# A second PSUM tile and a second gelu buffer for every other tile of the gMLP branch in the first iteration

## The chip, the cores and the metric

The kernel runs on all 8 NeuronCores of one Trainium2 chip. The 16384 tokens (2 sequences of 8192) are split into 8 parts of 2048; each core computes its part alone, with 32 tokens of the part before it as a halo for the causal convolution, and the weights are read by every core. The metric is the device time of the slowest core in microseconds (us).

## The reference

One encoder layer with two mixers beside each other, then a SwiGLU feed-forward and a final norm:

```python
D_MODEL = 1024; A_WIDTH = B_WIDTH = 512; GMLP_BLOCK = 128; A_HEADS = 4; CONV_WIDTH = 31; FFN_HIDDEN = 2816

xn = rms_norm(h, norm1_g)
z = xn @ w_in                                  # (tokens, 2048)
z_a, z_b = z[..., :1024], z[..., 1024:]
# gMLP on z_a, by blocks of 128 tokens
z_a = gelu(z_a);  u, v = split(z_a, 2)
v = layer_norm(v);  sg = einsum('hij,bnjhc->bnihc', masked w_s, v) + b_s
y_a = u * sg
# conformer convolution on z_b
a, g = split(z_b, 2);  y_b = silu(layer_norm(causal_depthwise_conv31(a * sigmoid(g)) + conv_b))
h = x + concat(y_a, y_b) @ w_out
h = h + swiglu(rms_norm(h, norm2_g));  y = rms_norm(h, final_norm_g)
```

## The kernel before, in words

A core's 2048 tokens are 16 tiles of 128 tokens, in 4 groups of 4. The text is a list of operations that a small recording layer (`Sched`) sorts into one queue for each engine, in the order in which the Python code calls them; it adds a semaphore wait wherever an operation reads or overwrites what another engine wrote or read. Nothing is reordered afterwards, so **the order of the calls is the order of each engine's queue**. The residual stream `xres`, 2048 x 1024 in float32, stays in SBUF for the whole program. All matrix products are bf16 with float32 sums in PSUM.

A first phase computes both mixers and the output projection, a second phase (from L700 on) the feed-forward. The first phase is a software pipeline of 5 iterations (`it`). In iteration `it` the gMLP branch works on group gY = it, the convolution and the output projection on group gZ = it - 1, and the norm, the transposes and the input product of the convolution branch (`zb_chunk`) on group gX = it + 1. The first iteration has no gZ. It therefore holds, for four tiles j = 0 to 3:

- `za_mm(0, j)` (L472): the gMLP input product of one tile, 16 matmuls of 128x512 on PE, 8 for the half v and then 8 for the half u, into the PSUM tile ZA.
- `gelu_ew(0, j)`: the gelu, by halves. ScalarE squares (L482), VectorE multiplies (L486), ScalarE takes the sigmoid (L490), VectorE multiplies (L493). It reads ZA and writes the SBUF tile gt, u in the left half and v in the right. L486 and L493 read ZA, so ZA is free for the next `za_mm` only after the last L493.
- `c_ln_sp(0, j)`: on VectorE the LayerNorm of v (L498, L499, seven small operations on a column, L508, L511); on PE the spatial product, 4 matmuls of 128x128 (L514) into P1; on VectorE the bias (L517) and the product with u (L519).
- `zb_chunk(0, j)`: 16 matmuls on PE (L447) into the pair PAG, a sigmoid on ScalarE (L452), a product on VectorE (L454).
- `make_dg(2)` and `make_dg(3)`, for j = 0 and 1: one VectorE operation each (L409) that writes the diagonal matrices of the convolution taps.

The prologue has already made the norm and the transposes of group 0. After the four tiles the iteration makes the transposes of group 1 (L424 on VectorE, L428 on PE, L433 on ScalarE) and then `zb_chunk` for group 1, whose odd chunks use the PSUM tile PO in place of PAG. From the second iteration on PO holds the output projection (`stage_F`), and the SBUF tile cT (four chunks of 128x512 float32) the result of the convolution (`conv_chunk`, L539). In the first iteration's tile loop both PO and cT are unused.

The calls of the tile loop before, as far as they concern the first iteration (L638 to L657):

```python
gelu_ew(gY, 0)                       # after za_mm(gY, 0)
for j in range(4):
    zb_chunk(0, j)
    if j < 3: za_mm(gY, j + 1)
    c_ln_sp(gY, j)
    if j < 2: make_dg(2 + j)
    if j < 3: gelu_ew(gY, j + 1)
```

Of the kernel before, what the change touches and what calls it, by code (L numbers as in the profile page):

```python
# [10 lines left out]
ALU = mybir.AluOpType  # L11
# [172 lines left out]
def build_program():  # L184
    nc = bass.Bass("TRN2", target_bir_lowering=False)
    S = Sched()
# [54 lines left out]
    with outer:  # L241
# [83 lines left out]
        with ph1:  # L325
# [139 lines left out]
                S.op("pool", lambda e: e.tensor_copy(out=hT[gb][:, :, 0:HALO], in_=hT[1 - gb][:, :, 512:512 + HALO]),  # L465
                     reads=r_hT[1 - gb], writes=[r_hTh[gb]])

            def za_mm(g, j):
                first = None
                for half in (1, 0):  # L470
                    for dc in range(8):
                        o = S.op("pe", lambda e, half=half, dc=dc: e.matmul(  # L472
                            ZA[:, half * 512:(half + 1) * 512], lhsT=xsT[:, dc, j * 128:(j + 1) * 128],
                            rhs=win[:, dc, half * 512:(half + 1) * 512], start=(dc == 0), stop=(dc == 7)),
                                 reads=[r_winA, r_xsT[j]], writes=[r_ZAh[half]])
                        first = first or o
                return first

            def gelu_ew(g, j):
                hv = [(gt[:, 512:1024], ZA[:, 512:1024], r_gtv, r_ZAh[1]), (gt[:, 0:512], ZA[:, 0:512], r_gtu, r_ZAh[0])]  # L480
                for (g_ap, z_ap, r_g, r_z) in hv:
                    S.op("act", lambda e, g_ap=g_ap, z_ap=z_ap: e.activation(out=g_ap, in_=z_ap, func=AF.Square,  # L482
                                                                             scale=float(np.sqrt(GELU_C))),
                         reads=[r_z], writes=[r_g])
                for (g_ap, z_ap, r_g, r_z) in hv:
                    S.op("dve", lambda e, g_ap=g_ap, z_ap=z_ap: e.scalar_tensor_tensor(  # L486
                        out=g_ap, in0=g_ap, scalar=1.0, in1=z_ap, op0=ALU.add, op1=ALU.mult),
                         reads=[r_g, r_z], writes=[r_g])
# [10 lines left out]
                S.op("dve", lambda e: e.bn_aggr(out=st_ap[:, 6:8], in_=st_ap[:, 0:6]), reads=[r_st], writes=[r_st])  # L499
                rsqrt_dve(st_ap[:, 7:8], r_st, LN_EPS, st_ap[:, 8:9], r_st, st_ap[:, 9:12], r_st, 1, iters=2)  # L500

            def c_ln_sp(g, j):
                t = 4 * g + j
                st_ap, r_st = lnv[t % 2]
                v = gt[:, 512:1024]
                u = gt[:, 0:512]
                ln_stats(v, r_gtv, st_ap, r_st)
                S.op("dve", lambda e: e.tensor_scalar(out=v, in0=v, scalar1=st_ap[:, 6:7], scalar2=st_ap[:, 8:9],  # L508
                                                      op0=ALU.subtract, op1=ALU.mult),
                     reads=[r_gtv, r_st], writes=[r_gtv])  # L510
                S.op("dve", lambda e: e.tensor_tensor(out=vng[:], in0=v, in1=gmg[:], op=ALU.mult),  # L511
                     reads=[r_gtv, r_gmg], writes=[r_vng])
                for h in range(4):
                    S.op("pe", lambda e, h=h: e.matmul(P1[:, 128 * h:128 * h + 128], lhsT=wsT[:, h, :],  # L514
                                                       rhs=vng[:, 128 * h:128 * h + 128], start=True, stop=True),
                         reads=[r_wsT, r_vng], writes=[r_P1])
                S.op("dve", lambda e: e.tensor_tensor(out=tsg, in0=P1[:], in1=bias_a[:], op=ALU.add),  # L517
                     reads=[r_P1, r_bias, r_gtv], writes=[r_gtv])
                S.op("dve", lambda e: e.tensor_tensor(out=ya[j][:], in0=tsg, in1=u, op=ALU.mult),  # L519
                     reads=[r_gtu, r_gtv], writes=[r_ya[j]])  # L520

            def c_yaT(g, j):
                for h in range(4):
# [106 lines left out]
            for it in range(NG + 1):  # L630
# [2 lines left out]
                gX = it + 1 if it + 1 < NG else None  # L633
                if gX is not None:
                    x_stats(gX)
                if gY is not None:
                    first = za_mm(gY, 0)
                    if gY == 0:  # L638
                        S.dma("pool", wout[:], wout_v, "wout", writes=[r_wout], after=[first])
                    if gY + 2 < NG:  # L640
                        load_x(gY + 2, after=[first])
                    gelu_ew(gY, 0)
                for j in range(4):
# [4 lines left out]
                    if gX is not None and it > 0:  # L648
                        xsT_tile(gX, j)
                    if gY is not None and j < 3:  # L650
                        za_mm(gY, j + 1)
                    if gY is not None:
                        c_ln_sp(gY, j)
                    if it == 0 and j < 2:
                        make_dg(2 + j)
                    if gY is not None and j < 3:
                        gelu_ew(gY, j + 1)  # L657
                if it == 0:
                    for j in range(4):
# [225 lines left out]
```

How the kernel before makes its waits and increments, by code:

```python
            def body(eng, ops=ops, e=e):  # L165
                for o in ops:
                    for key, val in o.waits:
                        eng.wait_ge(sems[key], val)
                    ins = o.fn(eng)
                    if o.is_dma:
                        ins.then_inc(sems["dma:" + o.semkey], 16)
                    elif o.needed:
                        ins.then_inc(sems[e], 1)
                mine = {}
                for o in ops:
                    if o.is_dma:
                        mine[o.semkey] = max(mine.get(o.semkey, 0), o.cum)
                for k, v in mine.items():
                    eng.wait_ge(sems["dma:" + k], self.dma_sems[k][-1][1])
```

## Time and profile before

| | us |
|---|---|
| median of 3 runs | 1017.1 (1016.87 to 1136.63) |
| the profiled execution, its own time | 1016.42 |
| its span, first to last instruction, on the slowest core (core 1) | 1014.9 |
| spans of the eight cores | 1011.4 to 1014.9 |
| PE busy | 823.9 (81%) |
| VectorE busy | 521.0 (51%) |
| ScalarE busy | 246.8 (24%) |
| mean granted clock of PE, by core | 0.927 to 0.932 of 2.4 GHz |

How to read it: PE is TensorE's matmuls, PEld its weight loads, DVE VectorE, ACT ScalarE, POOL GpSimd, SP SyncE. A row of a timeline gives the start in us from the start of the span, the time, the engine, the line of the kernel, the operation, out<-in with the shapes, the count of instructions that were put together, and in brackets the time that the engine was idle before it and whom it waited for. arena is the one SBUF tensor, PSALL the one PSUM tensor, so tiles are told apart by lines. Ends of matmuls are modelled, and a row of 16 overlaps the next by a little. PEclk is the granted clock as a share of 2.4 GHz; 0.5 is 1.2 GHz.

### The profile page before, as it was taken

Reading aid. Unit: us, or ns where it says so; the run is one execution under the profiler, and the core shown is the slowest. Engines: PE = TensorE matmul, PEld = TensorE weight load, DVE = VectorE, ACT = ScalarE, POOL = GpSimd, SP = SyncE. Lnnn points to the kernel's source line nnn. Section 1 sums busy time; section 2 is a strip of 40 time slices with the busy share of each in tenths; the row PEclk is TensorE's granted clock in tenths of the full one; section 3 lists DMA queues with packets and bytes.
Section 4 is the critical chain, followed back from the end, with each engine's and each line's share of the span. In section 5 each row is a group of like instructions: output and inputs, shape, how many; then the busy total and the mean of one; then the engine's idle time right before and its main releaser. Section 6 shows DMA issues by size and latency. Waiting matters only on the chain.

```text
span 1014.9 us, 11536 instructions; the slowest of 8 cores (1011.4 to 1014.9 us)
## 1 busy us (share of the span) xinstructions
PE 823.9 (81%) x3960; PEld 376.6 (37%) x3960; DVE 521.0 (51%) x916; ACT 246.8 (24%) x417; POOL 24.0 (2%) x34
## 2 busy tenths in 40 slices
PE   0266489787978985975799999999999999999880
PEld 0222234343433432432543444444444444444330
DVE  4377337655665566134735543434434344343675
ACT  1432143154325324223610011011010110111340
POOL 0000000000000001000000000000010000000000
PEclk9998599898989997979599999999999999999995
DMA  9980020000000035100000606033060230600224
GB/s 190 204 176 1 0 84 1 1 1 1 1 0 1 1 39 87 21 0 1 21 1 1 93 2 94 1 41 54 0 94 1 34 61 1 94 1 1 84 83 166
DMA packets 28378, 44.00 MB, mean 43 GB/s; under 512 B 896, under 2 KB 17408, under 8 KB 28320
## 3 DMA queue, kind: packets, MB, share of 16 engines
q0 software_dynamic: 22704, 23.59, 15.8%
q1 hardware_dynamic: 5616, 19.67, 5.8%
q8 instruction: 32, 0.52, 0.2%
q14 instruction: 26, 0.21, 0.1%
HBM read 58.46 MB, written 8.39 MB: 66 GB/s over the span
## 4 chain that ended last, share of the span: by engine, by line
PE 62%; DVE 19%; issue 8%; ACT 5%; DMA 4%; DVEq 1%; ACTq 0%; SPq 0%
PE PSALL L740 29%; PE PSALL L770 12%; PE PSALL L535 5%; PE PSALL L447 5%; PE PSALL L579 4%; DVE arena L774 4%; PE PSALL L472 4%; DMA arena<-x 2%; DVE arena L424 2%; DVE arena L584 1%; DVE arena L792 1%; DMA y<-arena 1%; ACT arena L565 1%; PE PSALL L428 1%; DVE arena L716 1%
## 5 line engine op out<-in xcount | busy, mean ns | idle before, releaser
L740 PE MATMUL PSALL<-arena 128*128 128x512 bf16 x1408 | 310.3, 380 | 0.0
L740 PEld LDWEIGHTS PSALL<-arena 128*128 128x128 bf16 x1408 | 138.1, 98 | 166.9 <-issue 1.7
L770 PE MATMUL PSALL<-arena 128*128 128x512 bf16 x704 | 166.9, 384 | 16.4 <-DVE arena L774 15.5
L747 DVE TENSOR_TENSOR arena<-arena,PSALL 128x512 bf16<-128x512 f32 x88 | 60.5, 688 | 221.8 <-PE PSALL L740 215.2
L774 DVE TENSOR_TENSOR arena<-arena,PSALL 128x1024 f32<-128x1024 f32 x128 | 154.5, 1220 | 31.8 <-PE PSALL L770 26.8
L745 ACT ACTIVATE arena<-PSALL 128x512 f32<-128x512 f32 x88 | 52.5, 597 | 387.5 <-PE PSALL L740 387.5
L535 PE MATMUL PSALL<-arena 128*128 128x512 bf16 x496 | 109.4, 379 | 0.0
L770 PEld LDWEIGHTS PSALL<-arena 128*128 128x128 bf16 x704 | 65.3, 98 | 113.0 <-issue 46.4
L472 PE MATMUL PSALL<-arena 128*128 128x512 bf16 x256 | 67.1, 422 | 13.1 <-DVE arena L493 10.8
L447 PE MATMUL PSALL<-arena 128*128 128x512 bf16 (+1 forms) x320 | 66.2, 364 | 8.6 <-DVE arena L454 7.4
L579 PE MATMUL PSALL<-arena 128*128 128x512 bf16 x256 | 65.2, 413 | 9.3 <-DVE arena L584 9.3
L535 PEld LDWEIGHTS PSALL<-arena 128*128 128x128 bf16 x496 | 47.7, 97 | 56.8
L428 PE MATMUL PSALL<-arena 128*128 128x128 bf16 (+1 forms) x136 | 13.7, 262 | 52.8 <-DVE arena L424 52.8
L472 PEld LDWEIGHTS PSALL<-arena 128*128 128x128 bf16 x256 | 26.8, 107 | 48.7 <-issue 26.9
L447 PEld LDWEIGHTS PSALL<-arena 128*128 128x128 bf16 x320 | 28.3, 104 | 42.0 <-issue 18.2
L579 PEld LDWEIGHTS PSALL<-arena 128*128 128x128 bf16 x256 | 26.0, 105 | 43.0 <-issue 20.7
L565 ACT ACTIVATE arena<-PSALL,arena 128x128 f32<-128x128 bf16 x64 | 29.2, 457 | 24.8 <-PE PSALL L561 20.0
L482 ACT ACTIVATE arena<-PSALL 128x512 f32<-128x512 f32 x32 | 17.5, 594 | 68.1 <-DVE arena L519 66.0
L428 PEld LDWEIGHTS PSALL<-arena 128*128 128x128 bf16 (+1 forms) x136 | 10.5, 118 | 58.0 <-issue 58.0
L584 DVE TENSOR_TENSOR arena<-arena,PSALL 128x1024 f32<-128x1024 f32 x16 | 19.5, 1217 | 21.2 <-PE PSALL L579 19.6
L586 ACT ACTIVATE arena<-arena 128x1024 bf16<-128x1024 f32 x16 | 16.9, 1057 | 46.7 <-DVE arena L584 46.7
L720 PE MATMUL PSALL<-arena 128*128 128x128 bf16 x128 | 15.9, 306 | 14.1 <-DVE arena L716 13.0
(65 smaller groups left out, 525.7 us busy)
## 6 DMA issues: line engine op xcount, KB each, us to landing
arena<-x SPq DMA_DIRECT2D x4, 2048.0 KB, 17.0
y<-arena SPq DMA_DIRECT2D x16, 512.0 KB, 2.7
arena<-w_gate POOLq DMA_DIRECT2D x6, 768.0 KB, 8.3
arena<-w_up POOLq DMA_DIRECT2D x6, 768.0 KB, 7.1
arena<-w_down POOLq DMA_DIRECT2D x6, 768.0 KB, 6.8
arena<-w_in POOLq DMA_DIRECT2D x2, 2048.0 KB, 38.5
arena<-w_out POOLq DMA_DIRECT2D x1, 2048.0 KB, 22.9
arena<-rows SPq DMA_DIRECT2D x3, 512.0 KB, 3.6
```

The costliest lines, as they stand in the source:

```text
L428: S.op("pe", lambda e, dc=dc: e.transpose(out=Pb[:, dc * 128:dc * 128 + npart], in_=xs[0:npart, dc * 128:(dc + 1) * 128], identity=identb[ ...
L447: S.op("pe", lambda e, pt=pt, c0=c0, dc=dc: e.matmul(pt[:, 0:ncols], lhsT=win[:, dc, c0:c0 + 128], rhs=rhs_fn(dc), start=(dc == 0), stop=( ...
L472: o = S.op("pe", lambda e, half=half, dc=dc: e.matmul(ZA[:, half * 512:(half + 1) * 512], lhsT=xsT[:, dc, j * 128:(j + 1) * 128], rhs=win[ ...
L535: S.op("pe", lambda e, tap=tap: e.matmul(pc[:], lhsT=dg[:, k * CW + tap, :], rhs=hT[gb][:, k, 2 + tap:2 + tap + 512], start=(tap == 0), st ...
L565: S.op("act", lambda e, k=k: e.activation(out=tb[:, k, :], in_=P0b[:, 128 * k:128 * k + 128], func=AF.Identity, scale=cpk[:, C_LG + k:C_LG ...
L579: S.op("pe", lambda e, half=half, ec=ec: e.matmul(PO[:, half * 512:(half + 1) * 512], lhsT=(yTa[j][:, ec, :] if ec < 4 else yTb[tbi][:, ec ...
L584: S.op("dve", lambda e: e.tensor_tensor(out=xres[:, t, :], in0=xres[:, t, :], in1=PO[:], op=ALU.add), reads=[r_x[t], r_PO, r_PO2], writes= ...
L740: S.op("pe", lambda e, wt=wt, pt=pt, dc=dc, c=c: e.matmul(pt[:], lhsT=wt[:, dc, c * 128:(c + 1) * 128], rhs=hnT[:, dc, gi * 512:(gi + 1) * ...
L745: S.op("act", lambda e, pg_t=pg_t, sl_t=sl_t: e.activation(out=sl_t[:], in_=pg_t[:], func=AF.Silu), reads=[r_pg], writes=[r_sl_t])
L747: S.op("dve", lambda e, pu_t=pu_t, sl_t=sl_t, c=c: e.tensor_tensor(out=actT[ab][:, c, :], in0=sl_t[:], in1=pu_t[:], op=ALU.mult), reads=[r ...
L770: S.op("pe", lambda e, half=half, c=c, db=db, j=j: e.matmul(PD[db][:, half * 512:(half + 1) * 512], lhsT=actT[ab][:, c, j * 128:(j + 1) * ...
L774: S.op("dve", lambda e, t=t, db=db: e.tensor_tensor(out=xres[:, t, :], in0=xres[:, t, :], in1=PD[db][:], op=ALU.add), reads=[r_x[t], r_PD[ ...
```

## The change

Odd tiles of the first iteration get their own buffers: `za_mm` writes PO in place of ZA, and the gelu writes chunk 0 (u) and chunk 1 (v) of cT in place of gt. Even tiles, and all tiles of later iterations, keep ZA and gt. `zg_sel(alt)` names the set. The second part of the change is in the tile loop: in the first iteration `gelu_ew(gY, j + 1)` is called right after `za_mm(gY, j + 1)`, ahead of `c_ln_sp(gY, j)` and `make_dg`; in later iterations it stays behind them.

```diff
+            def zg_sel(alt):
+                if alt:
+                    return PO, [r_PO, r_PO2], cT[:, 0, :], cT[:, 1, :], r_cT[0], r_cT[1]
+                return ZA, r_ZAh, gt[:, 0:512], gt[:, 512:1024], r_gtu, r_gtv
...
-            def gelu_ew(g, j):
-                hv = [(gt[:, 512:1024], ZA[:, 512:1024], r_gtv, r_ZAh[1]), (gt[:, 0:512], ZA[:, 0:512], r_gtu, r_ZAh[0])]
+            def gelu_ew(g, j, alt=False):
+                Z, r_Zh, G_u, G_v, r_gu, r_gv = zg_sel(alt)
+                hv = [(G_v, Z[:, 512:1024], r_gv, r_Zh[1]), (G_u, Z[:, 0:512], r_gu, r_Zh[0])]
...
+                A = (lambda jj: it == 0 and jj % 2 == 1)
...
                     if gY is not None and j < 3:
-                        za_mm(gY, j + 1)
+                        za_mm(gY, j + 1, alt=A(j + 1))
+                    if gY is not None and j < 3 and it == 0:
+                        gelu_ew(gY, j + 1, alt=A(j + 1))
                     if gY is not None:
-                        c_ln_sp(gY, j)
+                        c_ln_sp(gY, j, alt=A(j))
                     if it == 0 and j < 2:
                         make_dg(2 + j)
-                    if gY is not None and j < 3:
+                    if gY is not None and j < 3 and it > 0:
                         gelu_ew(gY, j + 1)
```

`za_mm` and `c_ln_sp` take the buffers from `zg_sel` in the same way; their operations are otherwise unchanged. Line numbers behind L467 grow by 6 to 10: L472 of before is L478 of the changed kernel, L486 and L493 of before are its L493 and L500, L498 is L505, L511 is L518, L514 is L521.

PE, ScalarE, GpSimd and SyncE have the same operations in the same order as before. VectorE's order changes. The first place is tile 0 of the first iteration. Before, it reads gelu of tile 0 (L486, L493), the product of zb (L454), and then the LayerNorm of tile 0 from L498 on:

```order
L486 SCALAR_TENSOR_TENSOR arena<-arena,PSALL 128x512 x2
L493 TENSOR_TENSOR arena<-arena,PSALL 128x512 x2
L454 TENSOR_TENSOR arena<-PSALL,arena 128x512
L498 BN_STATS arena<-arena 128x6
L499 BN_AGGR arena<-arena 128x2
```

In the changed kernel the same place on VectorE reads as follows, with L493 and L500 the gelu, and L505 the start of the LayerNorm of tile 0:

```order
L493 SCALAR_TENSOR_TENSOR arena<-arena,PSALL 128x512 x2
L500 TENSOR_TENSOR arena<-arena,PSALL 128x512 x2
L454 TENSOR_TENSOR arena<-PSALL,arena 128x512
L493 SCALAR_TENSOR_TENSOR arena<-arena,PSALL 128x512 x2
L500 TENSOR_TENSOR arena<-arena,PSALL 128x512 x2
L505 BN_STATS arena<-arena 128x6
L506 BN_AGGR arena<-arena 128x2
```

The four operations of the gelu of tile 1 have come between L454 and the LayerNorm of tile 0.

The second place is VectorE around the first `make_dg` (L409), between tile 0 and tile 1. Before:

```order
L517 TENSOR_TENSOR arena<-PSALL,arena 128x512
L519 TENSOR_TENSOR arena<-arena 128x512
L409 TENSOR_TENSOR arena<-arena 128x3968
L486 SCALAR_TENSOR_TENSOR arena<-arena,PSALL 128x512 x2
L493 TENSOR_TENSOR arena<-arena,PSALL 128x512 x2
L454 TENSOR_TENSOR arena<-PSALL,arena 128x512
L498 BN_STATS arena<-arena 128x6
```

And in the changed kernel, where L524 and L526 stand for L517 and L519:

```order
L524 TENSOR_TENSOR arena<-PSALL,arena 128x512
L526 TENSOR_TENSOR arena<-arena 128x512
L409 TENSOR_TENSOR arena<-arena 128x3968
L454 TENSOR_TENSOR arena<-PSALL,arena 128x512
L493 SCALAR_TENSOR_TENSOR arena<-arena,PSALL 128x512 x2
L500 TENSOR_TENSOR arena<-arena,PSALL 128x512 x2
L505 BN_STATS arena<-arena 128x6
```

Behind L409 stood the gelu of tile 1, and now stand the product of zb of chunk 1 and the gelu of tile 2.

## Rows read from the trace of the kernel before

**Rows 1.** The page's costliest groups: line, operation, count | busy, mean ns | idle before, releaser.

```profile
L472 PE MATMUL PSALL<-arena 128*128 128x512 bf16 x256 | 67.1, 422 | 13.1 <-DVE arena L493 10.8
```

**Rows 2.** Timeline of PE, first iteration: start, us, operation, count [idle before <-releaser].

```profile
50.29 5.31 PE L472 MATMUL PSALL<-arena 128*128 128x512 bf16 x16 [2.32 <-DMA arena<-w_in]
55.43 3.62 PE L447 MATMUL PSALL<-arena 128*128 128x512 bf16 x16
60.67 3.61 PE L472 MATMUL PSALL<-arena 128*128 128x512 bf16 x16 [1.62 <-DVE arena L493]
66.17 0.38 PE L514 MATMUL PSALL<-arena 128*128 128x128 bf16 x4 [1.89 <-DVE arena L511]
66.39 3.62 PE L447 MATMUL PSALL<-arena 128*128 128x512 bf16 x16
74.61 5.09 PE L472 MATMUL PSALL<-arena 128*128 128x512 bf16 x16 [4.60 <-DVE arena L493]
80.50 0.38 PE L514 MATMUL PSALL<-arena 128*128 128x128 bf16 x4 [0.79 <-DVE arena L511]
...
88.94 6.45 PE L472 MATMUL PSALL<-arena 128*128 128x512 bf16 x16 [4.60 <-DVE arena L493]
95.22 0.39 PE L514 MATMUL PSALL<-arena 128*128 128x128 bf16 x4
95.45 3.62 PE L447 MATMUL PSALL<-arena 128*128 128x512 bf16 x16
105.86 0.58 PE L514 MATMUL PSALL<-arena 128*128 128x128 bf16 x4 [6.79 <-DVE arena L511]
```

**Rows 3.** Timeline of all engines, tile 0 and the start of tile 1.

```profile
55.69 0.60 ACT L482 ACTIVATE arena<-PSALL 128x512 f32<-128x512 f32 x1 [1.09 <-PE PSALL L472]
...
58.32 1.28 DVE L486 SCALAR_TENSOR_TENSOR arena<-arena,PSALL 128x512 f32<-128x512 f32 x2
59.10 1.23 ACT L490 ACTIVATE arena<-arena 128x512 f32<-128x512 f32 x2 [2.81 <-DVE arena L486]
59.83 1.28 DVE L493 TENSOR_TENSOR arena<-arena,PSALL 128x512 f32<-128x512 f32 x2 [0.23 <-ACT arena L490]
60.23 0.58 ACT L452 ACTIVATE arena<-PSALL 128x512 f32<-128x512 f32 x1
...
61.03 0.68 DVE L454 TENSOR_TENSOR arena<-PSALL,arena 128x512 bf16<-128x512 f32 x1
61.63 0.68 DVE L498 BATCH_NORM_STATS2 arena<-arena 128x6 f32<-128x512 f32 x1
...
65.33 0.69 DVE L511 TENSOR_TENSOR arena<-arena 128x512 bf16<-128x512 f32 x1
...
68.07 4.28 DVE L409 TENSOR_TENSOR arena<-arena 128x3968 bf16<-128x3968 f32 x1
68.25 1.08 ACT L482 ACTIVATE arena<-PSALL 128x512 f32<-128x512 f32 x2 [7.43 <-DVE arena L519]
72.27 1.28 DVE L486 SCALAR_TENSOR_TENSOR arena<-arena,PSALL 128x512 f32<-128x512 f32 x2
```

**Rows 4.** Stretches of time: length, busy PE, PEld, DVE, ACT, POOL; PEclk, DMA share, GB/s.

```profile
74.00:78.00 4.00, 3.39 (x9) 1.26 (x10) 3.13 (x9) 0.76 (x2) 0.00 (x0) 0.57 0.00 0
78.00:84.00 6.00, 5.21 (x28) 2.31 (x26) 4.68 (x8) 1.08 (x2) 0.00 (x0) 1.00 0.00 1
...
88.00:94.00 6.00, 5.06 (x12) 1.80 (x13) 4.82 (x14) 1.08 (x3) 0.00 (x0) 0.50 0.01 3
94.00:100.00 6.00, 5.07 (x25) 2.19 (x23) 3.46 (x6) 2.30 (x5) 0.00 (x0) 0.94 0.00 0
100.00:106.00 6.00, 0.14 (x2) 0.17 (x3) 4.64 (x14) 0.50 (x2) 0.29 (x1) 0.63 0.00 0
```

**Rows 5.** Waits of PE after 119.5 us: us in total, times, longest (first and last of 14).

```profile
PE PSALL L770 <- DVE arena L774: 15.5, 33, 3.0
...
PE PSALL L561 <- ACT arena L569: 0.3, 1, 0.3
```

More of the change, by code:

```diff
@@ L466, in halo_copy, with za_mm @@
                      reads=r_hT[1 - gb], writes=[r_hTh[gb]])
-            def za_mm(g, j):
+            def zg_sel(alt):
+                if alt:
+                    return PO, [r_PO, r_PO2], cT[:, 0, :], cT[:, 1, :], r_cT[0], r_cT[1]
+                return ZA, r_ZAh, gt[:, 0:512], gt[:, 512:1024], r_gtu, r_gtv
+            def za_mm(g, j, alt=False):
+                Z, r_Zh, _, _, _, _ = zg_sel(alt)
                 first = None
@@ L472, in za_mm @@
                         o = S.op("pe", lambda e, half=half, dc=dc: e.matmul(
-                            ZA[:, half * 512:(half + 1) * 512], lhsT=xsT[:, dc, j * 128:(j + 1) * 128],
+                            Z[:, half * 512:(half + 1) * 512], lhsT=xsT[:, dc, j * 128:(j + 1) * 128],
                             rhs=win[:, dc, half * 512:(half + 1) * 512], start=(dc == 0), stop=(dc == 7)),
-                                 reads=[r_winA, r_xsT[j]], writes=[r_ZAh[half]])
+                                 reads=[r_winA, r_xsT[j]], writes=[r_Zh[half]])
                         first = first or o
                 return first
-            def gelu_ew(g, j):
-                hv = [(gt[:, 512:1024], ZA[:, 512:1024], r_gtv, r_ZAh[1]), (gt[:, 0:512], ZA[:, 0:512], r_gtu, r_ZAh[0])]
+            def gelu_ew(g, j, alt=False):
+                Z, r_Zh, G_u, G_v, r_gu, r_gv = zg_sel(alt)
+                hv = [(G_v, Z[:, 512:1024], r_gv, r_Zh[1]), (G_u, Z[:, 0:512], r_gu, r_Zh[0])]
                 for (g_ap, z_ap, r_g, r_z) in hv:
@@ L500, in ln_stats, with c_ln_sp @@
                 rsqrt_dve(st_ap[:, 7:8], r_st, LN_EPS, st_ap[:, 8:9], r_st, st_ap[:, 9:12], r_st, 1, iters=2)
-            def c_ln_sp(g, j):
+            def c_ln_sp(g, j, alt=False):
                 t = 4 * g + j
                 st_ap, r_st = lnv[t % 2]
-                v = gt[:, 512:1024]
-                u = gt[:, 0:512]
-                ln_stats(v, r_gtv, st_ap, r_st)
+                _, _, u, v, r_gu, r_gv = zg_sel(alt)
+                tsg_ = v
+                ln_stats(v, r_gv, st_ap, r_st)
                 S.op("dve", lambda e: e.tensor_scalar(out=v, in0=v, scalar1=st_ap[:, 6:7], scalar2=st_ap[:, 8:9],
                                                       op0=ALU.subtract, op1=ALU.mult),
-                     reads=[r_gtv, r_st], writes=[r_gtv])
+                     reads=[r_gv, r_st], writes=[r_gv])
                 S.op("dve", lambda e: e.tensor_tensor(out=vng[:], in0=v, in1=gmg[:], op=ALU.mult),
-                     reads=[r_gtv, r_gmg], writes=[r_vng])
+                     reads=[r_gv, r_gmg], writes=[r_vng])
                 for h in range(4):
@@ L516, in c_ln_sp @@
                          reads=[r_wsT, r_vng], writes=[r_P1])
[L517 to L520, printed above, removed]
+                S.op("dve", lambda e: e.tensor_tensor(out=tsg_, in0=P1[:], in1=bias_a[:], op=ALU.add),
+                     reads=[r_P1, r_bias, r_gv], writes=[r_gv])
+                S.op("dve", lambda e: e.tensor_tensor(out=ya[j][:], in0=tsg_, in1=u, op=ALU.mult),
+                     reads=[r_gu, r_gv], writes=[r_ya[j]])
             def c_yaT(g, j):
```

## The prediction

> **What bounds the kernel now.** I looked at the cores first: all eight lie between 1011.4 and 1014.9 us, so one trace, that of the slowest core, stands for all. The change touches one stretch, the first iteration of the main loop, from 50.29 us (the first gMLP matmul) to about 106 us. The list of costly groups says why somebody would look there: the gMLP input matmuls, L472, wait 10.8 us for L493, the last operation of the gelu [rows 1]. The PE timeline puts that wait wholly into this iteration: 1.62, 4.60 and 4.60 us before the groups that start at 60.67, 74.61 and 88.94 [rows 2]. These are the waits of tiles 1, 2 and 3 for the one PSUM tile ZA. A second wait stands in the same rows, that of the spatial matmuls (L514) for L511, the end of the LayerNorm: 1.89, 0.79 and 6.79 us. So I read the stretch as a loop whose mark is the start of L514: 66.17, 80.50, 95.22, 105.86. What sits between two marks is read from the timeline of all engines [rows 3].
>
> There the pace-setter of before is VectorE, not the buffer alone. After L514 of tile 0 come L517, L519 and then the 4.28 us of L409 (the conv diagonals, from 68.07); the squares of tile 1 are done on ScalarE by 69.33, but L486 of tile 1 starts only at 72.27, since it stands behind L409 in VectorE's order [rows 3]. VectorE does not overtake.
>
> **The change part by part.** Two edits go together. Odd tiles get their own PSUM (PO) and their own gelu memory (cT), so L472 of tile j+1 needs not wait for the gelu of tile j. And in this iteration the gelu of tile j+1 is written ahead of the LayerNorm of tile j, so its VectorE operations now stand before L498 of tile j. The orders of PE and ScalarE keep their rows; only VectorE's moves. That second edit is where I expect the time to go: L498 to L511 of tile j now wait behind four operations that need the matmuls of tile j+1, and PE needs L511 for L514, behind which zb of the next chunk is queued on PE.
>
> Step 1, tile 0. zb of chunk 0 still starts at 55.43 and takes 3.62 [rows 2]. A group directly behind another starts about 0.17 before the modelled end of the first (55.60 against 55.43), so the gMLP matmuls of tile 1 start at 58.88 instead of 60.67 and end at 62.50: a gain of 1.8 us on PE. Then comes the gelu of the u half, one operation after another: 0.09 to the square and 0.60 for it (55.60, 55.69), 0.10 handover, 0.68 for one L486 (a pair takes 1.28, of which 0.60 is the distance between two), 0.10, 0.62 for one sigmoid (half of 1.23), 0.10, and 0.60 until VectorE takes what stands behind L493 [rows 3]. That is 2.89 us, and L498 of tile 0 starts at 65.39, not at 61.63. From L498 to L514 it is 61.63 to 66.17, 4.54 us [rows 2, 3]. So L514 of tile 0 starts at 69.93 instead of 66.17: **3.76 us later**.
>
> Step 2, the two full periods. After L514: 0.22 to the next zb (66.17 to 66.39), 3.45 to the next gMLP group (3.62 less 0.17), 3.62 for that, 2.89 of gelu, 4.54 of LayerNorm: 14.72 us at full clock, all in series on one path. Before, two periods took 66.17 to 95.22, 29.05 us. Two of the new ones take 29.44: **0.39 us more**. L409 costs nothing here: it ends 6.18 us after L514 (68.07 + 4.28 less 66.17), zb's product and L486 of the v half follow by 7.4, and the u half is squared only at about 8.0. If that cover were gone, at most 4.28 us per period would come back, twice.
>
> Step 3, the last tile. Before: 95.22 to 105.86, 10.64 us. Now its gelu is done early; on the path lie 0.22, zb 3.62, 0.09, its sigmoid 0.58 and 0.22 (60.23 to 61.03), 0.60 for L454 (which stands ahead of L498), 4.54: 9.87 us, **0.77 us less**.
>
> At full clock the sum is 3.76 + 0.39 - 0.77 = 3.38 us slower.
>
> Step 4, the clock of TensorE. Here the trace of before shows the level on both sides, though not for the new gaps. In the gaps of 1.62 and 1.89 us the clock stayed at 2.4 GHz and the groups behind took 3.61 and 3.62. Across the gaps of 4.60 it went to 1.2 GHz: the granted clock is 0.57 in 74 to 78 us and 0.50 in 88 to 94, and the groups behind took 5.09 and 6.45 us; it is 1.00 in 78 to 84 and 0.94 in 94 to 100, and in the last gap 0.63 [rows 2, 4]. In the new order PE idles from the end of the gMLP matmuls to L514, 2.89 + 4.54 = 7.43 us, three times, longer than the gaps that cost the clock before (the last gap of before, 6.79, also did). So zb of chunks 1, 2 and 3 each starts at 1.2 GHz, and unlike before nothing beside it hides that: before, a slow group of tile 2 was still covered by VectorE up to 0.79 us [rows 2]. Price of one slow start: from nothing (clock held) over 5.09 - 3.62 = 1.47 and 5.31 - 3.62 = 1.69 to 6.45 - 3.62 = 2.83; the mean of the three seen is 2.0, which I take. L514 itself takes 0.58 instead of 0.38 where the clock is low (105.86), so 0.2 more each. Three times: **6.6 us**, between 0 and 9.1.
>
> Nothing further: PO and cT are next used after 119 us, long after their last reader here, and the rest of the kernel is moved as a whole. From 119.5 us on PE has no wait for a DMA among its 14 kinds of wait (the longest, 15.5 us, is for VectorE), so no transfer with a time of its own absorbs a delay [rows 5].
>
> Sum: 3.38 + 6.6 = 10.0 us. The profiled execution took 1016.42 us (span 1014.9), so **1026.4 us**. The median of the runs, 1017.1, lies 0.7 above that execution, which I leave inside the range.
>
> **The rivals.**
> A is the forecast.
> B, the clock holds through the gaps: 1016.4 + 3.4 = 1019.8 us. Against it: each gap of 4.60 lost the clock.
> C, the other side, faster: the waits for ZA go (10.8 us) and nothing takes their place, 1016.4 - 10.8 = 1005.6. It decides at one place: L514 of tile 0 would have to start no later than 66.17. For it speaks only that L472 is the group with the visible wait; against it, that L498 of tile 0 now stands behind a gelu that needs matmuls ending at 62.50, and that VectorE was seen not to overtake (L486 behind L409).
> D, much slower: the alternation never lets the clock come back, and six groups in series (gMLP of tiles 1 to 3, zb of chunks 1 to 3) each run as the slowest one seen, 6.45 us: 6 x 2.83 + 0.6 + 3.4 = 21.0 more, 1037.4. Against it: the clock was back at 1.00 in 78 to 84 after a slow start, and a busy stretch of the new order has two groups in a row. The Trainium skill, "TensorE: Matmul & The Clock Gate", section "A second HAM failure mode: psum-queue depth-cycling", speaks on this side: a kernel that cycled through PSUM banks every iteration idled often enough between groups that the clock swung, and lost its gain between bursts. By that rule the swing itself is to be expected, as in A; its full price is D; the trace of before shows the swing with one PSUM tile already.
> E, nothing to be seen: later stages absorb it, 1017. Against it stands that PE waits for no transfer afterwards. The same page, section "HAM oscillation — how this bites in real kernels", reports that double-buffering PSUM brought a kernel no further gain; by that the result would be E, and no row here shows such a test.
>
> **How the numbers follow.** A 0.78, B 0.10, C 0.03, D 0.03, E 0.06. A measurement of this kernel tells about 2%, 20 us, from no change. Only D reaches that on the slow side, and no case on the fast side but a larger C (0.01): within 2% is 0.96, slower 0.03, faster 0.01. The range goes from B, 1019.8, rounded down to 1019.5, to A with three of the worst slow starts, 1016.4 + 3.4 + 9.1 = 1028.9, plus the 0.7 of the median and about 1 us for the slowest of eight cores: 1031.
>
> **What would show it.** Right: L514 starts near 69.9, 86, 103 and 114 us; PE's wait for L493 before L472 is gone, and the wait for L511 before L514 grows from 9.5 us (1.89, 0.79, 6.79) to about 28 (three times 7.4, and 5 to 6 for the last); zb groups at 5 to 6.5 us with a granted clock near 0.5 behind each gap; the transposes and all that follows moved by one amount. Wrong: L498 of tile 0 starting before L493 of tile 1 has ended; zb groups at 3.62 (B); gMLP groups behind them also slow (D); or a wait after 119 us that shrinks by what the first stage lost (E).

## The result and the profile after

The changed kernel is slower: a median of 1028.31 us against 1016.67 us for the kernel before on the same chip, a ratio of 1.0115 with a 95% interval of 1.0103 to 1.0128. The forecast was 1026.4 us, in a range of 1019.5 to 1031. The profiled execution took 1027.71 us; its slowest core is core 0, with a span of 1026.2 us (cores 1020.7 to 1026.2), against 1014.9 us before, 11.3 us more. Some executions, of both kernels and of the experiments, had one die at a lower clock throughout; all ratios leave these out, the medians do not, and of buf_dg_late two executions are left, too few for a ratio.

First the page's costliest groups, the three that PE runs in the first iteration (line, operation, count | busy us, mean ns | idle before, releaser):

```profile
L447 PE MATMUL PSALL<-arena 128*128 128x512 bf16 (+1 forms) x320 | 70.8, 382 | 8.6 <-DVE arena L454 7.4
...
L478 PE MATMUL PSALL<-arena 128*128 128x512 bf16 x256 | 62.3, 400 | 3.7 <-DMA arena<-w_in 3.7
...
L521 PE MATMUL PSALL<-arena 128*128 128x128 bf16 x64 | 7.4, 249 | 39.4 <-DVE arena L518 39.0
```

The input matmuls of the gMLP branch (now L478) have lost the wait that [rows 1] showed: 10.8 us for VectorE before, none now; only the 3.7 us for the weights from memory are left. Their busy time has fallen from 67.1 to 62.3 us. A reader who stops here would expect a faster kernel. The spatial matmuls (L521) show where the wait went: 39.0 us for L518 over the whole run, and 28.6 us of it, in four waits, lie between 45 and 130 us. And L447, the zb matmuls, are busy for 70.8 us where they took 66.2.

The timeline of PE through the first iteration, on core 0, answers to [rows 2] (start, us, operation, count, idle before and releaser):

```profile
50.93 6.20 PE L478 MATMUL PSALL<-arena 128*128 128x512 bf16 x16 [3.67 <-DMA arena<-w_in]
56.96 3.62 PE L447 MATMUL PSALL<-arena 128*128 128x512 bf16 x16
60.42 3.62 PE L478 MATMUL PSALL<-arena 128*128 128x512 bf16 x16
71.56 0.58 PE L521 MATMUL PSALL<-arena 128*128 128x128 bf16 x4 [7.53 <-DVE arena L518]
71.94 5.96 PE L447 MATMUL PSALL<-arena 128*128 128x512 bf16 x16
77.74 3.62 PE L478 MATMUL PSALL<-arena 128*128 128x512 bf16 x16
88.89 0.58 PE L521 MATMUL PSALL<-arena 128*128 128x128 bf16 x4 [7.53 <-DVE arena L518]
89.26 5.83 PE L447 MATMUL PSALL<-arena 128*128 128x512 bf16 x16
94.93 3.62 PE L478 MATMUL PSALL<-arena 128*128 128x512 bf16 x16
106.08 0.58 PE L521 MATMUL PSALL<-arena 128*128 128x128 bf16 x4 [7.54 <-DVE arena L518]
106.46 5.77 PE L447 MATMUL PSALL<-arena 128*128 128x512 bf16 x16
118.23 0.58 PE L521 MATMUL PSALL<-arena 128*128 128x128 bf16 x4 [6.00 <-DVE arena L518]
```

The mark of the loop, L521, stands at 71.56, 88.89, 106.08 and 118.23, where it stood at 66.17, 80.50, 95.22 and 105.86. PE runs zb and the next input group without a break and then stands still for 7.5 us. Apart from the first input group (6.20), which stands behind a wait for its weights, all the slow groups are zb now (5.96, 5.83, 5.77), and the input groups behind them are fast (3.62); before, zb was fast and two of the input groups were slow.

The timeline of all engines, the u half of tile 1 and the way to the spatial matmul of tile 0, answers to [rows 3] (here L489 is the square, L493 and L500 the products, L497 the sigmoid, L505 to L518 the LayerNorm):

```profile
64.13 0.60 ACT L489 ACTIVATE arena<-PSALL 128x512 f32<-128x512 f32 x1 [1.13 <-PE PSALL L478]
...
64.90 0.69 DVE L493 SCALAR_TENSOR_TENSOR arena<-arena,PSALL 128x512 f32<-128x512 f32 x1 [1.04 <-ACT arena L489]
...
66.41 0.69 DVE L500 TENSOR_TENSOR arena<-arena,PSALL 128x512 f32<-128x512 f32 x1 [0.23 <-ACT arena L497]
67.02 0.69 DVE L505 BATCH_NORM_STATS2 arena<-arena 128x6 f32<-128x512 f32 x1
...
73.66 4.29 DVE L409 TENSOR_TENSOR arena<-arena 128x3968 bf16<-128x3968 f32 x1
...
78.00 0.60 ACT L452 ACTIVATE arena<-PSALL 128x512 f32<-128x512 f32 x1 [11.69 <-PE PSALL L447]
```

This is the chain of step 1. The input matmuls of tile 1 end at 64.04; square, product, sigmoid, product follow, one engine after the other, and L505, the LayerNorm of tile 0, gets VectorE only at 67.02, though its input had been ready since the gelu of tile 0 ended at 60.24. Below it, L409 runs from 73.66 to 77.95 and zb's sigmoid starts at 78.00: it lies beside zb (71.94 to 77.90), as step 2 had it.

The clock, in stretches of 4 us, answers to [rows 4] (length, busy PE, PEld, DVE, ACT, POOL, then PEclk, DMA share, GB/s):

```profile
66.00:70.00 4.00, 0.00 (x0) 0.00 (x0) 2.88 (x11) 0.31 (x1) 0.00 (x0) 0.55 1.10 172
...
78.00:82.00 4.00, 3.35 (x16) 1.33 (x14) 1.38 (x2) 1.74 (x4) 0.00 (x0) 1.00 0.00 0
...
86.00:90.00 4.00, 1.11 (x6) 0.71 (x7) 2.51 (x8) 0.00 (x0) 0.00 (x0) 0.50 0.00 0
...
94.00:98.00 4.00, 4.00 (x21) 1.81 (x19) 2.21 (x3) 1.20 (x2) 0.00 (x0) 1.00 0.00 0
```

The granted clock is 0.55 in the gap, with PE idle, is 1.00 again in 78 to 82 us, is 0.50 around the end of the next gap, and 1.00 in 94 to 98.

### The profile page after: what moved, and what is told of

Read it like the earlier page. It is cut to its first block, busy times and chain, and to the rows that moved or that the text cites. A ratio compares the mean times of both kernels' runs of the same rounds, so it can differ in the third digit from the quotient of the medians.

```text
span 1026.2 us, 11526 instructions; the slowest of 8 cores (1020.7 to 1026.2 us)
## 1 busy us (share of the span) xinstructions
PE 826.8 (81%) x3960; PEld 378.4 (37%) x3960; DVE 522.0 (51%) x916; ACT 247.3 (24%) x417; POOL 24.0 (2%) x34
## 4 chain that ended last, share of the span: by engine, by line
PE 64%; DVE 18%; issue 7%; DMA 6%; ACT 4%; DVEq 1%; ACTq 0%; POOL 0%; SPq 0%; POOLq 0%
PE PSALL L750 28%; PE PSALL L780 12%; PE PSALL L447 7%; PE PSALL L542 5%; PE PSALL L586 5%; DMA arena<-w_in 5%; DVE arena L784 4%; PE PSALL L478 4%; DVE arena L591 1%; DVE arena L424 1%; DMA y<-arena 1%; DVE arena L726 1%; DVE arena L505 1%; PE PSALL L730 1%; ACT arena L572 1%
## 5 line engine op out<-in xcount | busy, mean ns | idle before, releaser
L780 PE MATMUL PSALL<-arena 128*128 128x512 bf16 x704 | 166.8, 384 | 15.6 <-DVE arena L784 14.7
L447 PE MATMUL PSALL<-arena 128*128 128x512 bf16 (+1 forms) x320 | 70.8, 382 | 8.6 <-DVE arena L454 7.4
L478 PE MATMUL PSALL<-arena 128*128 128x512 bf16 x256 | 62.3, 400 | 3.7 <-DMA arena<-w_in 3.7
L447 PEld LDWEIGHTS PSALL<-arena 128*128 128x128 bf16 x320 | 29.8, 109 | 45.3 <-issue 24.2
L521 PE MATMUL PSALL<-arena 128*128 128x128 bf16 x64 | 7.4, 249 | 39.4 <-DVE arena L518 39.0
L478 PEld LDWEIGHTS PSALL<-arena 128*128 128x128 bf16 x256 | 25.8, 102 | 35.0 <-issue 9.7
L452 ACT ACTIVATE arena<-PSALL 128x512 f32<-128x512 f32 (+1 forms) x20 | 10.4, 518 | 88.1 <-PE PSALL L447 84.1
L489 ACT ACTIVATE arena<-PSALL 128x512 f32<-128x512 f32 x32 | 17.9, 594 | 53.9 <-DVE arena L526 42.8
## 6 DMA issues: line engine op xcount, KB each, us to landing
arena<-w_in POOLq DMA_DIRECT2D x2, 2048.0 KB, 39.7
```

The costliest lines, as they stand in the source:

```text
L447: S.op("pe", lambda e, pt=pt, c0=c0, dc=dc: e.matmul(pt[:, 0:ncols], lhsT=win[:, dc, c0:c0 + 128], rhs=rhs_fn(dc), start=(dc == 0), stop=( ...
L478: o = S.op("pe", lambda e, half=half, dc=dc: e.matmul(Z[:, half * 512:(half + 1) * 512], lhsT=xsT[:, dc, j * 128:(j + 1) * 128], rhs=win[: ...
L780: S.op("pe", lambda e, half=half, c=c, db=db, j=j: e.matmul(PD[db][:, half * 512:(half + 1) * 512], lhsT=actT[ab][:, c, j * 128:(j + 1) * ...
```

## The experiments

Nine kernels were run, in three sets on one chip each set. The ratios, to the kernel before on the same chip:

| kernel | second buffers | gelu ahead of the LayerNorm | L409 moved | extra matmuls | median us | ratio, 95% interval |
|---|---|---|---|---|---|---|
| changed kernel | yes | yes | | | 1028.31 | 1.0115, 1.0103 to 1.0128 |
| buf_only | yes | | | | 1016.26 | 1.0006, 0.9996 to 1.0016 |
| order_only | | yes | | | 1029.67 | 1.0139, 1.0117 to 1.0161 |
| after_dg_late | yes | yes | yes | | 1028.05 | 1.0119, 1.0100 to 1.0139 |
| after_filler | yes | yes | | in the gaps | 1021.75 | 1.0059, 1.0039 to 1.0079 |
| before_dg_late | | | yes | | 1010.89 | 0.9947, 0.9929 to 0.9965 |
| buf_dg_late | yes | | yes | | see below | |
| buf_only_warm | yes | | | in the gaps | 1015.56 | 0.9993, 0.9983 to 1.0004 |
| buf_dg_warm | yes | | yes | in the gaps | 1007.03 | 0.9906, 0.9891 to 0.9921 |
| buf_dg_warm_tail | yes | | yes | gaps and tail | 1003.34 | 0.9877, 0.9860 to 0.9895 |

**The two halves of the change apart.** The second buffers alone, with the gelu call back at its old place:

```diff
-                    if gY is not None and j < 3 and it == 0:
-                        gelu_ew(gY, j + 1, alt=A(j + 1))
                     if gY is not None:
                         c_ln_sp(gY, j, alt=A(j))
...
-                    if gY is not None and j < 3 and it > 0:
-                        gelu_ew(gY, j + 1)
+                    if gY is not None and j < 3:
+                        gelu_ew(gY, j + 1, alt=A(j + 1))
```

> The changed kernel with the old place of the gelu call: odd tiles use PO and cT, but the gelu of tile j+1 is again written behind the LayerNorm of tile j. Order theory (the loss comes from the gelu's place in VectorE's queue): the loss is gone. The starts of the spatial matmuls keep the distances of before, 14.33 us for the first period, since VectorE with L409 still sets them; the second period shrinks from 14.72 to about 14.3 and the last from 10.64 to about 9.9, because the input matmuls of tile 3 and the squares are done early. Time about 1015 us, 1.6 below before. Buffer theory (alternating PSUM tiles swing the clock and cost the time, whatever the order): most of the 11.6 us stays, 1024 us or more.

Measured: 1016.26 us, ratio 1.0006, so the loss is gone and the order theory holds; but of the 1.6 us that I had expected to win, nothing is there. The PE timeline of its slowest core, core 3:

```profile
66.90 0.59 PE L521 MATMUL PSALL<-arena 128*128 128x128 bf16 x4 [4.84 <-DVE arena L518]
67.28 5.48 PE L447 MATMUL PSALL<-arena 128*128 128x512 bf16 x16
...
81.42 0.59 PE L521 MATMUL PSALL<-arena 128*128 128x128 bf16 x4 [5.21 <-DVE arena L518]
```

The input matmuls are done early, as meant (those of tile 2 run from 72.59 to 76.21), and the next L521 still waits for VectorE. So the idle time gathers in one gap of 4.8 to 5.3 us, and the zb group behind it starts slowly (5.48 for 3.62). The first two periods are 14.52 and 14.15 us, about as expected, and the last is 11.19 instead of 9.9. The other cores have gaps of 2.5 to 7.0 us at these places, a last zb of 5.30 to 6.11 us and a last period of 11.5 to 12.5; from the first L521 to the last they take 40.2 to 41.2 us, where the cores of the kernel before take 38.9 to 39.7, and behind it 905.7 to 906.5 against 906.8 to 909.0, which was not taken apart. With the single buffer the gap stood ahead of the input group, whose slow start VectorE covered; with two it stands ahead of zb, and in the last period, where no L409 covers it, that counts.

The new order alone, on the single buffers:

```diff
-                A = (lambda jj: it == 0 and jj % 2 == 1)
+                A = (lambda jj: False)
```

> The changed kernel without the second buffers: all tiles use ZA and gt, and in the first iteration the gelu of tile j+1 is written ahead of the LayerNorm of tile j as in the changed kernel. Tiles 0 to 2 of the first group are therefore gated with the gelu of the tile behind them; the work is the same. Order theory: as slow as the changed kernel or up to 1.8 us slower, 1028 to 1030 us, since only the input matmuls of tile 1 wait for ZA (up to 1.8 us); spatial matmuls wait about 7.5 us behind each input group of tiles 1 to 3. Buffer theory: back to about 1017 us, as no second PSUM tile is used.

Measured: 1029.67 us, ratio 1.0139. All of the loss comes with the order, and the buffers make it smaller, if anything. (This kernel leaves out what keeps the gelu of a tile until it has been used, so it serves for its time alone.) PE on its slowest core:

```profile
61.83 5.30 PE L478 MATMUL PSALL<-arena 128*128 128x512 bf16 x16 [3.65 <-DVE arena L500]
74.72 0.58 PE L521 MATMUL PSALL<-arena 128*128 128x128 bf16 x4 [7.58 <-DVE arena L518]
75.09 6.06 PE L447 MATMUL PSALL<-arena 128*128 128x512 bf16 x16
```

The wait for ZA, 3.65 us ahead of the input matmuls of tile 1, is back, longer than the 1.8 expected (the other cores have from none to 2.75), and the wait ahead of L521 is 7.5 to 7.6 us with or without second buffers. The buffer theory of the clock falls here too: zb takes 6.06 us though one PSUM tile serves all the input matmuls.

**Does L409 cost anything in the changed kernel?**

```diff
-                    if it == 0 and j < 2:
-                        make_dg(2 + j)
...
                         zb_chunk(gX, j, alt=(gZ is None and j % 2 == 1))
+                    if it == 0 and j in (2, 3):
+                        make_dg(j)
```

> The changed kernel with the two L409 operations of the tile loop moved behind the third and fourth zb chunk of the next group, where VectorE waits. Order theory: L409 lay beside the matmuls of zb and the input product, so the time is that of the changed kernel, 1028 us within 1.5, and the distances of the spatial matmuls stay near 17.2 us. Rival (VectorE's load in the loop, with L409 ahead of zb's product, sets the pace in the changed kernel too): 4.3 us less for each of two periods, about 1020 us.

Measured: 1028.05 us, ratio 1.0119 against 1.0115. Nothing is won. VectorE on its slowest core:

```profile
71.37 0.69 DVE L526 TENSOR_TENSOR arena<-arena 128x512 bf16<-128x512 f32 x1
76.50 0.69 DVE L454 TENSOR_TENSOR arena<-PSALL,arena 128x512 bf16<-128x512 f32 x1 [4.44 <-ACT arena L452]
```

Where L409 stood, between L526 and zb's product L454, VectorE now waits 4.44 us for ScalarE, which waits for zb.

**The price of the clock.** The changed kernel with matmuls that nobody reads in the gaps:

```diff
                         gelu_ew(gY, j + 1, alt=A(j + 1))
+                        for _ in range(30):
+                            S.op("pe", lambda e: e.matmul(P0[:], lhsT=xsT[:, 0, 0:128], rhs=win[:, 0, 0:512],
+                                                          start=True, stop=True),
+                                 reads=[r_winA, r_xsT[0]], writes=[r_P0])
```

> The changed kernel with 30 more matmuls of 128x512 behind the input matmuls of tiles 1, 2 and 3, into the free PSUM tile P0, which nobody reads: 30 x 0.216 = 6.5 us of work in each gap of 7.5 us. Clock theory: the clock stays at 2.4 GHz, the three zb groups behind the gaps take 3.62 instead of about 5.8 us and the spatial matmuls 0.38 instead of 0.58, so about 6.6 to 7.2 us are won: 1021 to 1022 us, and the periods fall from 17.2 to about 14.8 us. If the slow zb groups have another cause than the idle gap (the bank that they write, or what VectorE and ScalarE do beside them), they stay at 5.8 us and the time at 1028 us or above.

Measured: 1021.75 us, ratio 1.0059, 6.0 us above the kernel before, where the changed kernel's 1.0115 is 11.7 us: 5.7 us are won, of the 6.6 that step 4 had. PE on its slowest core, where L663 is the filling:

```profile
62.65 6.64 PE L663 MATMUL PSALL<-arena 128*128 128x512 bf16 x29
70.35 0.38 PE L521 MATMUL PSALL<-arena 128*128 128x128 bf16 x4 [1.06 <-DVE arena L518]
70.57 3.62 PE L447 MATMUL PSALL<-arena 128*128 128x512 bf16 x16
...
85.17 0.38 PE L521 MATMUL PSALL<-arena 128*128 128x128 bf16 x4 [1.06 <-DVE arena L518]
```

zb takes 3.62 us again, on all eight cores and behind each of the three gaps, L521 0.38, and a period is 14.82 us (70.35 to 85.17) where step 2 had 14.72 at full clock. From the first input matmul to the last L521 this core takes 51.04 to 109.84, 58.80 us, against 50.29 to 105.86, 55.57 us, before: 3.2 us more, and the sum at full clock was 3.38.

**What does pace the kernel before?** Its two L409 moved as in the diff above, and nothing else:

> The kernel before with its two L409 operations of the tile loop moved behind the third and fourth zb chunk of the next group, nothing else. Order theory: in the kernel before VectorE sets the pace and L409 stands ahead of the gelu of the next tile, so each of two periods falls from 14.3 and 14.7 us to that of the last one, 10.6 us, which holds no L409: about 7.8 us less, 1009 us. Buffer theory (the wait of the input matmuls for ZA sets the pace): that wait stays and the time too, 1015 to 1017 us.

Measured: 1010.89 us, ratio 0.9947, by which 5.4 us are won of the 7.8 expected. The wait for ZA was not the limit; VectorE's queue was. PE on its slowest core, core 6, and then on core 5 of the same execution:

```profile
67.03 0.38 PE L514 MATMUL PSALL<-arena 128*128 128x128 bf16 x4 [0.41 <-DVE arena L511]
...
72.15 3.61 PE L472 MATMUL PSALL<-arena 128*128 128x512 bf16 x16 [1.28 <-DVE arena L493]
77.87 0.38 PE L514 MATMUL PSALL<-arena 128*128 128x128 bf16 x4 [2.11 <-DVE arena L511]
78.09 5.30 PE L447 MATMUL PSALL<-arena 128*128 128x512 bf16 x15
```

```profile
76.28 0.38 PE L514 MATMUL PSALL<-arena 128*128 128x128 bf16 x4 [2.11 <-DVE arena L511]
76.50 3.62 PE L447 MATMUL PSALL<-arena 128*128 128x512 bf16 x16
```

The first period is 10.84 us, near the 10.6 expected, but the second 11.52: behind gaps of 1.28 and 2.11 us zb takes 5.30 on core 6 and 3.62 on core 5, and the granted clock from 78 to 80 us is 0.55 on core 6 and 1.00 on core 5. That is 0.9 of what did not come. Another 0.9 is that the first L514 of core 6 starts at 67.03 instead of 66.17. And the 14.7 us of the second period, from which the 7.8 were worked out, is that of core 1; on six of the eight cores of the kernel before it is 13.95 to 13.98.

The two cores had not come to that zb alike: ahead of the input matmuls of tile 1 PE had idled 2.93 us on core 6, which then ran them in 5.10 us, and 0.52 us on core 5. The four cores that had idled 1.36 us or more there (0, 2, 4 and 6) all lost the clock at this zb, and the four with 0.77 or less all kept it. That is one execution, and not a shown cause.

Second buffers with L409 moved, the gelu at its old place:

> Second buffers (PO and cT for odd tiles), the gelu at its old place behind the LayerNorm, and the two L409 operations moved as in the kernel above. Order theory: with L409 gone from the queue the second buffers come to count: the squares of tile j+1 are done before L519 of tile j, L486 follows at once, and a period falls to about 9.9 us: about 10 us less than before, 1006 to 1007 us, 2 us less than with the move alone. Rival (the buffers bring nothing, or swing the clock): as with the move alone, 1009 us, or more.

Measured: 1011.62 and 1010.38 us, no better than with the move alone; the 1006 to 1007 expected did not come. The spans of the cores in the profiled execution run from 999.7 to 1010.1 us. The fastest, core 2, and then the slowest, core 4:

```profile
64.74 0.38 PE L521 MATMUL PSALL<-arena 128*128 128x128 bf16 x4 [2.98 <-DVE arena L518]
...
74.74 0.38 PE L521 MATMUL PSALL<-arena 128*128 128x128 bf16 x4 [2.71 <-DVE arena L518]
...
84.57 0.38 PE L521 MATMUL PSALL<-arena 128*128 128x128 bf16 x4 [2.54 <-DVE arena L518]
```

```profile
67.04 0.58 PE L521 MATMUL PSALL<-arena 128*128 128x128 bf16 x4 [6.10 <-DVE arena L518]
67.42 6.19 PE L447 MATMUL PSALL<-arena 128*128 128x512 bf16 x16
```

Core 2 keeps the clock, and its periods are 10.00 and 9.83 us, those that were expected. Core 4 has a gap of 6.10 us ahead of its first L521, loses the clock, and pays 6.19 us for zb. Cores 1, 5, 6 and 7 also lost it behind gaps of 2.49 to 2.71 us (zb 4.86 to 4.98). But not all that parts the cores is the clock. VectorE on core 2, and then on core 4:

```profile
51.15 0.27 DVE L616 MEMSET arena<- 64x256 f32 x1 [2.98 <-DMA arena<-wsn]
```

```profile
53.45 0.27 DVE L616 MEMSET arena<- 64x256 f32 x1 [4.70 <-DMA arena<-wsn]
```

Before VectorE can start on tile 0 it waits for the spatial weights (wsn) from memory. On core 4 it starts 2.30 us later than on core 2, and the first L521 stands 2.30 us later (67.04 against 64.74). Of the 10.4 us between the two spans these are 2.30, the slow starts in the first two periods 4.24 (12.74 and 11.33 us against 10.00 and 9.83), and 3.86 lie behind the last L521 and were not taken apart. The slowest of eight cores is what is measured. So the gaps were filled, here and with the buffers alone. One helper serves the last three kernels:

```diff
+            def keep_warm(n, ps_ap, r_ps):
+                for _ in range(n):
+                    S.op("pe", lambda e: e.matmul(ps_ap, lhsT=win[:, 0, 0:128], rhs=win[:, 0, 0:512],
+                                                  start=True, stop=True),
+                         reads=[r_winA], writes=[r_ps])
...
                         za_mm(gY, j + 1, alt=A(j + 1))
+                    if it == 0 and j < 3:
+                        keep_warm((18, 18, 18)[j], P0[:], r_P0)
```

> The kernel with second buffers and the gelu at its old place, plus 18 matmuls of 128x512 that nobody reads behind the input matmuls of tiles 1, 2 and 3 (3.9 us in gaps of about 5 us). Theory: without them the buffers bring PE's input matmuls forward, the idle time gathers in one gap of 4.8 to 5.3 us ahead of each spatial matmul, and the slow start then falls on zb, which is on the path; that took back the 1.6 us that I had expected of the buffers alone. With the clock held, the zb groups take 3.62 us, the last period falls from 11.2 to about 9.9, and the time is about 1.5 us under before, ratio near 0.9985. Rival (the buffers are worth nothing here, whatever the clock): ratio 1.000 or above.

Measured: 1015.56 us, ratio 0.9993 with an interval of 0.9983 to 1.0004. That leans to the theory's side and doesn't settle it: no change lies inside. Its slowest core, core 2, and then core 0:

```profile
66.06 0.69 DVE L524 TENSOR_TENSOR arena<-arena 128x512 bf16<-128x512 f32 x1
68.13 0.39 PE L527 MATMUL PSALL<-arena 128*128 128x128 bf16 x4
...
96.41 0.38 PE L527 MATMUL PSALL<-arena 128*128 128x128 bf16 x4 [2.77 <-DVE arena L524]
96.63 3.62 PE L447 MATMUL PSALL<-arena 128*128 128x512 bf16 x16
```

```profile
95.97 0.38 PE L527 MATMUL PSALL<-arena 128*128 128x128 bf16 x4 [2.77 <-DVE arena L524]
96.19 5.30 PE L447 MATMUL PSALL<-arena 128*128 128x512 bf16 x16
```

Core 2 kept the clock to the last zb, and is the only one that did: core 0 lost it there behind the same gap of 2.77 us, and the six others lost it one tile earlier, behind 3.15 us (zb 5.25 to 5.30), at no cost, since VectorE sets that period (14.0 us with the clock or without). So the clock was not held throughout, and yet the last period is 9.84 us on seven cores, and on these the way from the first spatial matmul to the last is 38.1 to 38.2 us, where the cores of the kernel before take 38.9 to 39.7: inside the loop 0.7 to 1.6 us are won. They are lost ahead of it. The first L527 shows no wait for VectorE; it starts 2.07 us after L524, where the next one, which does wait, starts 0.84 after its own. The first 18 matmuls lasted 1.23 us too long on this core and five others (0.7 and 0.4 on the last two), and delayed what they were to serve.

With L409 moved, and 14, 8 and 8 matmuls:

> Second buffers, the gelu at its old place, L409 moved behind the loop, plus 14, 8 and 8 matmuls that nobody reads behind the input matmuls of tiles 1, 2 and 3. Theory: the slowest core of the version without them lost the clock in the gaps, a core that kept it had periods of 10.0, 9.8 and 9.8 us and a span of 999.7; with the gaps filled all cores come near that: slowest core 1001 to 1004 us, time 1003 to 1005 us, 6 to 7 us less than with L409 moved alone. Rival (cores differ by something else, such as when the input weights land): no change, 1010 to 1011 us.

Measured: 1007.03 us, ratio 0.9906, about 4 us under the move alone, where 6 to 7 were expected. The three periods on its slowest core, core 0, are 10.0, 9.8 and 9.8 us, as on six of the other cores (core 3 lost the clock once). What is left lies outside the loop, and the rival is right in part: the fastest core, core 7, has the same periods and a span of 999.4 us, 6.3 less than core 0. Of these, 2.6 are the spatial weights (VectorE's L622 starts at 53.66 on core 0 and 51.03 on core 7, the first L527 at 67.25 and 64.63), and 3.7 lie behind the last L527, 1.1 of them in the group of 48 zb matmuls behind the iteration (13.02 us for 11.93). This last part the next kernel fills too:

```diff
                         zb_chunk(0, j)
+                    if it == 0 and j == 3:
+                        keep_warm(24, ZA[:, 0:512], r_ZAh[0])
...
                     for j in range(4):
+                        keep_warm(10 if j == 0 else 6, ZA[:, 0:512], r_ZAh[0])
                         xsT_tile(gX, j, alt=(j % 2 == 1))
+                    keep_warm(4, ZA[:, 0:512], r_ZAh[0])
```

> As the kernel above, with 24 more such matmuls behind zb of the last tile, 10 behind the last spatial matmul and 4 to 6 around each of the four transposes, all into ZA. Theory: the clock is held to the end of the iteration; the group of 48 matmuls falls from 12.5 to 13.4 us to about 10.5 and the transposes from 1.01 to 0.6, 3 to 4 us less than the kernel above: 999 to 1001 us. Rival (the filling matmuls delay the transposes behind them by as much as they win): no change against the kernel above.

Measured: 1003.34 us, ratio 0.9877. By the two ratios that is 2.9 us under the kernel above, just short of the 3 to 4 expected, and the two intervals overlap at their ends (0.9891 to 0.9895); the 999 to 1001 were missed by a little more than the kernel above had missed its 1003 to 1005. PE on its slowest core, the last transposes and the group of 48:

```profile
104.72 0.61 PE L428 MATMUL PSALL<-arena 128*128 128x128 bf16 x8 [0.36 <-DVE arena L424]
...
106.58 10.52 PE L447 MATMUL PSALL<-arena 128*128 128x512 bf16 x48 [0.39 <-ACT arena L433]
```

0.61 and 10.52 us, where the kernel before takes 1.01 and 13.43; the 10.52 is the same on all eight cores. Six cores end between 998.2 and 999.5 us, and two, with the same periods, at 1002.5 and 1003.5; what keeps these two behind the loop was not tried. This version beats both kernels.

## Why the prediction was right, step by step

The steps are held against the marks of core 0 after and those of core 1 before ([rows 2]). The two cores are not the same, so the first difference is that the input matmuls start 0.64 us later (50.93).

- Step 1, tile 0, forecast 3.76 us. From the first input matmul to the first L521 it is 20.63 us against 15.88, 4.75 more. Of this, 0.89 is the slower first input group of this core (6.20 against 5.31) and 0.10 the gap, 7.53 instead of the 7.43 worked out. The rest is 3.76. The end of this path, PE's, was right; its beginning hangs on something the prediction did not see. The 15.88 us of before are not PE's own pace, since VectorE came late to the gelu of tile 0 (L486 at 58.32), behind a wait for the spatial weights:

```profile
52.59 0.27 DVE L609 MEMSET arena<- 64x256 f32 x1 [2.94 <-DMA arena<-wsn]
```

  On seven of the eight cores of before the first L514 follows this row by 13.6 to 13.8 us; in the changed kernel the first L521 follows PE's input matmuls instead. So 3.76 is the number of a core on which the weights come as on core 1. By the medians of the eight cores the first mark moves from 66.2 to 70.7.
- Step 2, two periods, forecast 0.39 at full clock and 2.2 for each slow start, 4.8 together. Measured 34.52 against 29.05: 5.47 (five of the other cores before take 28.3). L409 is free there, as after_dg_late shows.
- Step 3, the last tile, forecast 0.77 less and one slow start, 1.43 more. Measured 12.15 against 10.64: 1.51.
- Step 4, the slow starts, forecast 2.0 each and 0.2 for L521. Measured 2.34, 2.21 and 2.15 on core 0, mean 2.23, and 0.16 for L521 (zb follows 0.38 behind it instead of 0.22). Filling the gaps gave 5.7 us back, where the step said 6.6 between 0 and 9.1.
- What follows moved as a whole: from the last L521 to the end it is 907.97 us against 909.04, 1.07 less; the group of 48 itself lost 1.54 less (11.89 us against 13.43).

0.64 + 4.75 + 5.47 + 1.51 - 1.07 is 11.3, the difference of the spans. The forecast of 10.0 was short by a slow start that is 0.2 longer than the mean I took, three times, by a gap 0.1 longer, three times, and by the difference of cores, 0.64 + 0.89 - 1.07, whose parts nearly cancel by luck. Of what was to be seen, the forecast of the L521 wait, about 28 us, came as 28.6. The starts listed beside it (86, 103 and 114 us for the second to fourth mark) are not those that the steps give, 86.9, 103.8 and 115.8; on core 3 of the changed kernel, whose first input matmul starts at 50.33 us, like core 1 before, the marks are 69.95, 86.77, 103.70 and 115.72.

The rivals: B (the clock holds) is what after_filler makes by force, 1021.75 us where B had 1019.8; by itself the clock did not hold. C (the waits for ZA go and nothing takes their place) fell at the place that was named, L521 of tile 0. D fell, since each input group behind a slow zb was fast. E fell, since nothing absorbed the delay: the span is 11.3 us longer. (The 15.5 us of [rows 5] are the sum of 33 waits, the longest 3.0; that no wait there is for a DMA holds.)

With two PSUM tiles taking turns the trace shows a swing of the clock, but order_only shows the same one, 6.06 us for zb, with one tile; here its cause is VectorE's order and not the cycling. The Trainium skill, "TensorE: Matmul & The Clock Gate", section "A second HAM failure mode: psum-queue depth-cycling", tells of a kernel that cycled through PSUM banks, whose clock swung and which paid for the slow starts between its bursts. The cost is the one seen here, the occasion is not. The Trainium skill, same page, section "HAM oscillation — how this bites in real kernels", reports that double-buffering PSUM brought a kernel no further gain. That agrees with buf_only (1.0006).

## What to carry to other kernels

A wait that stands out in a profile is worth only what the next wait behind it leaves: before a buffer is doubled, write down what the consumer will wait for once the buffer is free, in the order of its queue. Where an engine takes its work in program order, calling a producer earlier puts it ahead of somebody else's critical work; here the gelu of the next tile went ahead of the LayerNorm that PE was waiting for, and moving one long operation that nobody needed yet (L409) was worth more than both edits. And since the slow start falls on the group behind a gap, ask which group that is, and whether anything covers it: the input groups of the kernel before were covered by VectorE, the last zb of buf_only was not.

## What the runs showed that I had not expected

- The second buffers by themselves win nothing. They gather PE's idle time into one gap (4.84 to 5.27 us on the slowest core) and move the slow start onto zb, which shows in the last period; buf_only_warm bears this out inside the loop, but its whole time (0.9993) does not settle it.
- With the old order the first spatial matmul mostly follows the arrival of the spatial weights, which differs by core: VectorE goes on at 53.66 and 51.03 us on two cores of buf_dg_warm, and the first spatial matmul starts 13.6 us after that on both. The same wait stands in the kernel before (52.59).
- The clock can be lost behind gaps much shorter than the 4.60 us of the kernel before, and differently on cores with the same gaps just ahead: behind 1.28 and 2.11 us it was lost on core 6 and held on core 5 of one execution (zb 5.30 and 3.62 us), behind 2.77 us it was lost on one core and held on another of buf_only_warm. With eight cores the slowest counts, so a gap that loses the clock on some of them can cost as if it did on all: cores of buf_dg_late lay 10.4 us apart, 4.2 of it by slow starts, those of the kernel before 3.5. What decides it on a given core was not tried.
- Matmuls that nobody reads can pay for themselves: with the buffers and L409's move, filling the gaps and the transposes came to 1003.34 us, where the same kernel without them, on another chip, took 1010.38 and 1011.62. Too many of them stand in the way, as the first 18 of buf_only_warm did by 1.23 us.
